# Normalised key tiles written once over 128 partitions and placed by DMA, and the queries' logarithm stored by residue

## The chip, the cores and the metric

The kernel runs on all 8 cores of one Trainium2 chip. Each core computes one of the eight batch entries, the program is the same on every core, and the cores do not exchange data. The metric is the device time of the slowest core in microseconds (us). The kernel is written by hand: every engine (TensorE for matmuls, here PE; VectorE, here DVE; ScalarE, here ACT; GpSimd, here POOL; SyncE, here SP) has its own list of instructions, and semaphores order them against each other.

## What is computed

The reference is a two-layer encoder trunk. What matters for this change is its first half, for a sequence of 2048 tokens and a width of 1024:

```
h = rmsnorm(x, norm_mix_g[l])
proj = einsum('bsd,de->bse', h, w_in[l])            # 1024 -> 4352
qa, ka, va, qb, kb, vb, ga, gb = split(proj, ...)
qa = rmsnorm(qa.reshape(B, S, 8, 64), qnorm_a_g[l])  # 8 heads of 64, norm per head
ka = rmsnorm(ka.reshape(B, S, 8, 64), knorm_a_g[l])
qb = rmsnorm(qb.reshape(B, S, 8, 64), qnorm_b_g[l])  # 8 query heads
kb = rmsnorm(kb.reshape(B, S, 2, 64), knorm_b_g[l])  # 2 key heads
ya = dilated_mixer(qa, ka, va, ...)   # windows (128,1), (512,4), (2048,16)
yb = banded_attention(qb, kb, vb, ...) # +-128 tokens, with a sink logit
```

Then come a gated merge of the two branches, a SwiGLU block and a small per-layer embedding term, which the change leaves alone.

## The kernel before

**Layout.** Activations lie transposed: the 1024 features in 8 chunks of 128 partitions, the tokens along the free axis, in four stretches of 512 tokens (n = 0 to 3). The dilated branch works on heads in four pairs (c = 0 to 3). A pair's two heads share one 128-partition tile: head 0 on partitions 0 to 63 (U0), head 1 on 64 to 127 (U1).

**Units.** A projection of 128 output features for 512 tokens is a "unit" (`qk_unit`). It consists of eight matmuls into a PSUM bank (L1129), a square on ACT into `sq` (L1307), one matmul with a block-diagonal matrix of ones that sums the squares of each head (L1150), a logarithm and an exponential on ACT which make the reciprocal root in `scr` (L1315, L1317), and on DVE the product bank x gain x `scr`, written in bf16 (L1408). There are 16 query units and 16 key units of the dilated branch in a layer (`q_unit`, `k_unit`), and 16 query and 4 key units of the banded branch (`qb_unit`, `kb_unit`), so 52 in a layer and 104 in the program.

**Where the keys go.** The score matmuls contract over all 128 partitions. So that head 0's scores see only head 0's keys, there are two key buffers for each of two pair buffers, `kbuf[b][0]` and `kbuf[b][1]`; the first holds head 0's keys on partitions 0 to 63 and zeros on the others, the second the reverse. They lie in the space of the residual tile, and the program calls them X. The banded branch's `kb[0]` and `kb[1]` lie in the tile G. A key unit therefore ends in two DVE instructions of 64 partitions each, which read the two halves of the bank and write the two buffers.

**Where the queries go.** `qv_` holds the queries of a pair by residue of the position modulo 16: element 128 r + 32 n + s is token 512 n + 16 s + r. The DVE product of a query unit reads both its inputs with a stride of 16 elements (16 runs of 32) and writes runs of 32.

**The attention steps.** One pair is 40 steps. A step's `front` is a bank of scores on PE (L1170), an exponential on ACT (L1325) and a product with the bias table on DVE (L1435); its `back`, three steps later, is the product with the values on PE (L1188). Sums are copied or added by DVE (L1442, L1450), turned into reciprocals by ACT (L1332, L1336) and applied by DVE (L1458). Between the steps the program puts the matmuls of the next pair's units, a few at each step by a budget (`Fill`, `weave`), so the units for pair c + 1 are computed under the steps of pair c. When pair c + 1 begins, what is left of them is issued first (`fill.drain`). The first pair's units are computed ahead (`upfront`). Pair 0 runs with the units of pair 1 and eight value units, pair 1 with those of pair 2 and the four `kb` units, pair 2 with those of pair 3 and four value units of the banded branch, pair 3 with eight `qb` units.

**Order.** The order on each engine is that of the list `plan`; each engine goes through it and takes its own parts. The first front of a pair waits for the pair's last unit (`done`, the semaphore that its DVE product raises). SP issues the stores of values to a scratch tensor (`vscr<-X`, L1634) and their loads back in three arrangements (`G<-vscr`, L1645), the loads and stores of x, and nothing else in the plan; it stops at each wait in the plan's order. POOL issues the weight loads (L1558), each when a ring slot has been read for the last time.

Of the kernel before, what the change touches and what calls it, by code (L numbers as in the profile page):

```python
# [18 lines left out]
EPS = 1e-6  # L19
NEG = -30000.0  # L20
NVL = 36
# [33 lines left out]
def build(n_layers=2):  # L55
# [26 lines left out]
    with ExitStack() as stack:  # L82
# [12 lines left out]
        skf = sb("skf", [128, 8], F32)  # L95
        vecs = sb("vecs_s", [128, 2 * NVL], F32)
# [17 lines left out]
        make("usq", "rs")  # L114
        make("nsq")
# [219 lines left out]

        def qk_unit(l, key, wcol, width, n, gcol, dst, banks, stat, ready):
            u = dict(l=l, n=n, gcol=l * NVL + gcol, dst=dst)

            def mm(k):
                def f():  # L340
                    if k == 0:
                        u["bank"] = take(banks())
                    s = slot_of[key]
                    put("mm", bank=u["bank"], k=k, lhsT=W3(s, 8, width)[:, k, wcol:wcol + 128], rhs=hc(k, n), h=h_tok(k, n), w=w_at[key])
                    if k == 7:
                        h_gate[n] = w_gate[s] = u["bank"]["full"]
                        si = rot("sq", range(4))
                        u["si"], u["sq"] = si, tick("usq")
                        put("usq", u=u, gate=sq_gate[si])
                return f  # L350

            def fin():
                ri = rot("scr", range(4))
                u["ri"], u["gate"], u["rs"], u["stat"], u["ready"] = ri, scr_gate[ri], tick("rs"), take(stat()), ready()
                sq_gate[u["si"]] = u["stat"]["full"]
                scr_gate[ri] = u["bank"]["free"]
                u["done"] = u["bank"]["free"]
                put("ufin", u=u)
            return [(0.216, mm(k)) for k in range(8)], (0.216, fin), u
# [741 lines left out]
        def tensor(e):  # L1101
# [8 lines left out]
            for it in plan:  # L1110
# [40 lines left out]
                elif kind == "front":  # L1151
                    st = it["st"]
                    if "pair" in st:
                        l_, c_ = st["pair"]
                        if new(pair_units[l_][c_][-1]["done"]):
                            e.wait_ge(*at(pair_units[l_][c_][-1]["done"]))
                        if new(clr_x[l_][c_ % 2]):
                            e.wait_ge(*at(clr_x[l_][c_ % 2]))
                    else:
                        l_ = st["branch_b"]  # L1160
                        for u in (kb_units[l_][st["kt"] // 4], qb_units[l_][st["b"] // 4][-1]):
                            if new(u["done"]):
                                e.wait_ge(*at(u["done"]))
                        if new(clr_kb[l_]):
# [108 lines left out]
        def scalar(e):  # L1273
# [7 lines left out]
            for it in plan:  # L1281
# [26 lines left out]
                elif kind == "ufin":  # L1308
# [6 lines left out]
                    e.activation(out=scr[ri][:, :], in_=psb[stat["b"]][:, :], func=AF.Ln, bias=64.0 * EPS).then_inc(sem[stat["free"][0]], 1)  # L1315
# [54 lines left out]
        def vector(e):  # L1370
# [11 lines left out]
            for it in plan:  # L1382
# [13 lines left out]
                elif kind == "ufin":  # L1396
# [6 lines left out]
                    for rows, out, tr in u["dst"]:  # L1403
                        i0, i1 = psb[u["bank"]["b"]][rows, :], scr[u["ri"]][rows, :]
                        if tr:
                            i0 = i0.rearrange("p (s r) -> p r s", r=16)
                            i1 = i1.rearrange("p (s r) -> p r s", r=16)
# [200 lines left out]
        def sync(e):  # L1608
# [20 lines left out]
            for it in plan:  # L1629
                kind = it["kind"]  # L1630
                if kind == "vfin":
# [80 lines left out]
```

## Time and profile before

| | |
|---|---|
| median of 3 runs | 2247.37 us (2247.36 to 2248.51) |
| the profiled execution | 2246.46 us |
| its span (slowest core, core 2) | 2244.9 us |
| spans of the 8 cores | 2240.0 to 2244.9 us |
| mean granted TensorE clock of the cores | 0.981 to 0.987 |
| PE matmul busy | 2071.9 us (92%) |
| DVE busy | 1145.6 us (51%) |
| ACT busy | 945.4 us (42%) |
| POOL busy | 186.7 us (8%) |

The span is the time from the first to the last instruction of the core; 1.6 us of the profiled execution lie outside it. A share of busy time is an average over stages of different kinds: the two stages with the dilated attention lie at 84 to 286 us and at 1183 to 1391 us, and the rest is mostly dense matmul. A granted clock of 1.0 stands for 2.4 GHz; the lower level is 1.2 GHz, and a matmul of 512 columns then takes 0.63 instead of 0.38 us from start to end.

### The profile page before, as it was taken

What the parts mean: (1) busy time and instruction counts of PE and PEld (TensorE: products, weight loads), DVE (VectorE), ACT (ScalarE), POOL (GpSimd) and SP (SyncE); (2) the same over time, 40 slices, a digit from 0 to 9 for tenths busy, and PEclk for the clock granted to TensorE, in tenths of its full rate; (3) what the DMA queues carried; (4) which work ended last, traced back from release to release, by engine and by line L of the source; (5) the groups of instructions that cost most, each with busy time, mean ns of one, the idle gap of its engine ahead of it and who ended that gap; (6) DMA issues with size and microseconds to landing.
All of it is one profiled execution on the core that took longest, in us unless ns stands there. A gap on an engine that the chain in (4) does not pass through costs nothing.

```text
span 2244.9 us, 33321 instructions; the slowest of 8 cores (2240.0 to 2244.9 us)
## 1 busy us (share of the span) xinstructions
PE 2071.9 (92%) x10702; PEld 1016.7 (45%) x10912; DVE 1145.6 (51%) x1931; ACT 945.4 (42%) x1527; POOL 186.7 (8%) x201
## 2 busy tenths in 40 slices
PE   5888879899999999999988887798999999999998
PEld 1555534344444444444446564243444444444443
DVE  3788876555421221126856887755554112211376
ACT  4688995444311001113656889834523110011232
POOL 4110000010110001000130100000000100010000
PEclk8999999999999999999999999999999999999999
DMA  8641341474644304431253423344535722062113
GB/s 232 109 60 33 54 113 20 57 132 57 94 61 57 38 1 52 66 38 28 99 104 76 53 48 56 86 57 57 113 46 86 94 30 32 1 89 29 29 35 135
DMA packets 235073, 149.23 MB, mean 66 GB/s; under 512 B 88795, under 2 KB 212859, under 8 KB 234875
## 3 DMA queue, kind: packets, MB, share of 16 engines
q0 software_dynamic: 152240, 85.01, 30.1%
q1 hardware_dynamic: 82668, 62.09, 9.3%
q8 instruction: 96, 1.57, 0.3%
q14 instruction: 69, 0.57, 0.1%
HBM read 211.07 MB, written 21.00 MB: 103 GB/s over the span
## 4 chain that ended last, share of the span: by engine, by line
PE 80%; ACT 8%; issue 5%; DVE 4%; DMA 2%; ACTq 0%; SPq 0%; another core or an unknown queue 0%; DVEq 0%; POOLq 0%
PE ps L1224 27%; PE ps L1129 14%; PE ps L1237 13%; PE ps L1199 5%; PE ps L1249 4%; PE ps L1210 4%; PE ps L1188 3%; PE ps L1170 3%; ACT YP L1325 2%; PE ps L1140 2%; PE ps L1119 1%; ACT G L1332 1%; ACT scr L1315 1%; PE ps L1258 1%; DMA X<-x 1%
## 5 line engine op out<-in xcount | busy, mean ns | idle before, releaser
L1224 PE MATMUL ps<-hT,ring 128*128 128x512 bf16 x2760 | 605.8, 379 | 3.0
L1129 PE MATMUL ps<-hT,ring 128*128 128x512 bf16 x1777 | 473.1, 387 | 29.9 <-ACT scr L1343 13.2
L1224 PEld LDWEIGHTS ps<-hT,ring 128*128 128x128 bf16 x2816 | 275.6, 98 | 332.2
L1351 ACT ACTIVATE scr<-ps 128x512 f32<-128x512 f32 x176 | 95.5, 595 | 629.9 <-PE ps L1224 618.2
L1325 ACT ACTIVATE YP<-ps 128x512 bf16<-128x512 f32 x504 | 290.3, 591 | 157.7 <-PE ps L1170 153.9
L1515 DVE TENSOR_TENSOR G<-ps,scr 128x512 bf16<-128x512 f32 x176 | 113.3, 686 | 465.7 <-PE ps L1224 443.2
L1237 PE MATMUL ps<-G,YP 128*128 128x512 bf16 x1380 | 303.7, 379 | 1.5
L1129 PEld LDWEIGHTS ps<-hT,ring 128*128 128x128 bf16 x1856 | 182.3, 99 | 199.4 <-issue 43.3
L1435 DVE TENSOR_TENSOR YP<-YP,Ebuf 128x512 bf16<-128x512 bf16 x504 | 203.6, 420 | 105.2 <-ACT YP L1325 101.9
L1188 PE MATMUL ps<-YP,G 128*128 128x256 bf16 (+2 forms) x1072 | 195.2, 272 | 33.2 <-DVE YP L1435 15.4
L1237 PEld LDWEIGHTS ps<-G,YP 128*128 128x128 bf16 x1408 | 137.7, 98 | 166.2
L1522 DVE TENSOR_TENSOR X<-ps,X 128x512 f32<-128x512 f32 x128 | 87.3, 690 | 177.1 <-PE ps L1237 170.1
L1394 DVE SCALAR_TENSOR_TENSOR hT<-X,vd,scr 128x512 bf16<-128x512 f32 x192 | 129.3, 746 | 64.1 <-ACT scr L1300 64.0
L1188 PEld LDWEIGHTS ps<-YP,G 128*128 128x128 bf16 x1080 | 92.6, 100 | 125.8 <-issue 63.2
L1408 DVE SCALAR_TENSOR_TENSOR X<-ps,vd,scr 128x512 bf16<-128x512 f32 (+1 forms) x128 | 106.4, 833 | 77.2 <-ACT scr L1317 76.5
L1170 PE MATMUL ps<-X 128*128 128x128 bf16 (+1 forms) x896 | 128.0, 249 | 13.3 <-ACT YP L1325 10.5
L1343 ACT ACTIVATE scr<-ps 128x512 f32<-128x512 f32 x128 | 75.7, 597 | 130.8 <-PE ps L1129 120.7
L1290 ACT ACTIVATE hT<-X 128x2048 bf16<-128x2048 f32 x48 | 89.6, 1899 | 90.7 <-DVE X L1508 42.1
L1249 PE MATMUL ps<-hT,ring 128*128 128x512 bf16 x499 | 119.6, 379 | 0.7
L1210 PE MATMUL ps<-G,ring 128*128 128x512 bf16 x500 | 113.3, 379 | 1.1 <-DMA ring<-w_out 0.5
L1558 POOL DMA_DIRECT2D ring<-w_in x66 | 58.1, 888 | 607.7 <-PE ps L1129 370.2
L1140 PE MATMUL ps<-ring,hT 128*128 128x256 bf16 (+1 forms) x768 | 90.5, 256 | 7.7 <-ACT sq L1307 5.7
(89 smaller groups left out, 1799.6 us busy)
## 6 DMA issues: line engine op xcount, KB each, us to landing
ring<-w_in POOLq DMA_DIRECT2D x42, 512.0 KB, 9.2
X<-x SPq DMA_DIRECT2D x16, 1024.0 KB, 17.5
YP<-w_ffn_down POOLq DMA_DIRECT2D x8, 1408.0 KB, 18.8
ring<-w_ffn_gate POOLq DMA_DIRECT2D x20, 512.0 KB, 8.2
ring<-w_ffn_up POOLq DMA_DIRECT2D x20, 512.0 KB, 9.9
ring<-w_out POOLq DMA_DIRECT2D x8, 1024.0 KB, 11.3
xscr<-X SPq DMA_DIRECT2D x8, 1024.0 KB, 4.2
X<-xscr SPq DMA_DIRECT2D x8, 1024.0 KB, 14.6
```

Of the source, the lines that this page charges most:

```text
L1129: mm = e.matmul(psb[bank["b"]][:, :], lhsT=it["lhsT"], rhs=it["rhs"], start=(k == 0), stop=(k == 7))
L1140: mm = e.matmul(it["out"], lhsT=it["lhsT"], rhs=it["rhs"], start=(it["k"] == 0), stop=(it["k"] == 7))
L1170: mm = e.matmul(psb[bank["b"]][:, c0:c1], lhsT=lhsT, rhs=rhs, start=True, stop=True)
L1188: mm = e.matmul(oap(psb[bank["b"]][:, :]), lhsT=lhsT, rhs=P[st["ps"]][:, c0:c1], start=(it["first"] and j == 0), stop=(st["last"] and end) ...
L1210: mm = e.matmul(psb[bank["b"]][:, :], lhsT=it["lhsT"], rhs=it["rhs"], start=(k == 0), stop=(k == 7))
L1224: mm = e.matmul(psb[bank["b"]][:, :], lhsT=it["W"][:, wi, k, it["mi"] * 128:(it["mi"] + 1) * 128], rhs=hc(k, n), start=(k == 0), stop=(k = ...
L1237: mm = e.matmul(psb[bank["b"]][:, :], lhsT=WD[:, k, m2 * 128:(m2 + 1) * 128], rhs=hid[:, it["n"], k, :], start=(k == 0), stop=(k == 10))
L1249: mm = e.matmul(psb[bG["b"]][:, :], lhsT=it["W"][:, k, it["mi"] * 128:(it["mi"] + 1) * 128], rhs=hc(k, n), start=(k == 0), stop=(k == 7))
L1325: e.activation(out=P[st["ps"]], in_=psb[bank["b"]][:, :], func=AF.Exp).then_inc(sem[bank["free"][0]], 1)
L1394: e.scalar_tensor_tensor(out=hc(c, n), in0=xc(c, n), scalar=vd[:, it["col"] + c:it["col"] + c + 1], in1=scr[ri][:, :], op0=ALU.mult, op1=A ...
L1435: e.tensor_tensor(out=pv, in0=pv, in1=ev, op=ALU.mult).then_inc(sem["pm"], 1)
L1515: e.tensor_tensor(out=hid[:, n, it["fi"], :], in0=psb[bank["b"]][:, :], in1=scr[it["ris"][n]][:, :], op=ALU.mult).then_inc(sem[bank["free" ...
```

## The change

Three things are changed.

1. Every key unit (20 in a layer, 40 in all) writes its product once, with all 128 partitions, into one of four new staging tiles `ktmp`. A new plan item `kplace` lets SP wait for that write and issue two DMAs from SBUF to SBUF, of 64 partitions x 512 bf16 (64 KB) each, into the two key buffers. Each raises semaphore `kd0` to `kd3` of its staging tile by 16. The staging tile is chosen when the unit is created, not when it runs: the `kb` units of a layer are created first, so that `kb` unit n and key unit n of every pair use `ktmp` n.
2. The DVE product of a key unit waits until the DMAs that read its staging tile the last time have landed, and the first front of a pair (and of the banded branch) waits for the landing of the pair's key DMAs in addition to the old wait.
3. For the query units of the dilated branch, the logarithm on ACT reads the PSUM bank with a stride of 16 and writes `scr` by residue, so the DVE product reads `scr` in a row. The bank is still read by DVE with a stride of 16.

```
@@ qk_unit
-            u = dict(l=l, n=n, gcol=l * NVL + gcol, dst=dst)
+            u = dict(l=l, n=n, gcol=l * NVL + gcol, dst=dst, keys=None)
+            if len(dst) == 2:
+                u["kt"] = rot("kt", range(4))
+                u["dst"] = [(ALLP, ktmp[u["kt"]][:, :], False)]
...
                 u["done"] = u["bank"]["free"]
+                if "kt" in u:
+                    u["ready"] = [*(u["ready"] or ()), *([kt_at[u["kt"]]] if kt_at[u["kt"]] else [])]
+                    kt_at[u["kt"]] = u["keys"] = tick(f"kd{u['kt']}", 32)
                 put("ufin", u=u)
+                if "kt" in u:
+                    put("kplace", u=u, parts=[(to, ktmp[u["kt"]][rows, :]) for rows, to, _ in dst])
@@ tensor, front of a pair
+                        for u in pair_units[l_][c_]:
+                            if new(u["keys"]):
+                                e.wait_ge(*at(u["keys"]))
@@ scalar, ufin
-                    e.activation(out=scr[ri][:, :], in_=psb[stat["b"]][:, :], func=AF.Ln, bias=64.0 * EPS).then_inc(sem[stat["free"][0]], 1)
+                    ssq = psb[stat["b"]][:, :]
+                    dst = scr[ri][:, :]
+                    if u["dst"][0][2]:
+                        ssq = ssq.rearrange("p (s r) -> p r s", r=16)
+                        dst = dst.rearrange("p (r s) -> p r s", r=16)
+                    e.activation(out=dst, in_=ssq, func=AF.Ln, bias=64.0 * EPS).then_inc(sem[stat["free"][0]], 1)
@@ vector, ufin
-                            i1 = i1.rearrange("p (s r) -> p r s", r=16)
+                            i1 = i1.rearrange("p (r s) -> p r s", r=16)
@@ sync
+                if kind == "kplace":
+                    u = it["u"]
+                    e.wait_ge(*at(u["done"]))
+                    for to, src in it["parts"]:
+                        e.dma_start(out=to, in_=src).then_inc(sem[f"kd{u['kt']}"], 16)
```

What this does to the order on the engines is shown at three places. The line numbers of the changed kernel are higher by 12 to 27.

**DVE, pair 1 of layer 0**, from the first query unit's product on. Before:

```order
L1408 SCALAR_TENSOR_TENSOR X<-ps5,vd,scr0 128x16x32
L1442 COPY X<-ps2 128x16x32
L1435 TENSOR_TENSOR YP<-YP,Ebuf 128x512 x2
L1442 COPY X<-ps3 128x16x32
L1435 TENSOR_TENSOR YP<-YP,Ebuf 128x512
L1458 TENSOR_TENSOR YP<-X,G 64x4x128
L1408 SCALAR_TENSOR_TENSOR X<-ps6,vd,scr1 64x512 x2
L1435 TENSOR_TENSOR YP<-YP,Ebuf 128x512
L1458 TENSOR_TENSOR YP<-X,G 64x4x128
L1442 COPY X<-ps2 128x16x32
L1435 TENSOR_TENSOR YP<-YP,Ebuf 128x512 x2
L1408 SCALAR_TENSOR_TENSOR G<-ps4,vd,scr2 64x512 x2
```

The same stretch of DVE in the changed kernel:

```order
L1430 SCALAR_TENSOR_TENSOR X<-ps5,vd,scr0 128x16x32
L1464 COPY X<-ps2 128x16x32
L1457 TENSOR_TENSOR YP<-YP,Ebuf 128x512 x2
L1464 COPY X<-ps3 128x16x32
L1457 TENSOR_TENSOR YP<-YP,Ebuf 128x512
L1480 TENSOR_TENSOR YP<-X,G 64x4x128
L1430 SCALAR_TENSOR_TENSOR ktmp0<-ps6,vd,scr1 128x512
L1457 TENSOR_TENSOR YP<-YP,Ebuf 128x512
L1480 TENSOR_TENSOR YP<-X,G 64x4x128
L1464 COPY X<-ps2 128x16x32
L1457 TENSOR_TENSOR YP<-YP,Ebuf 128x512 x2
L1430 SCALAR_TENSOR_TENSOR ktmp0<-ps4,vd,scr2 128x512
```

Nothing has moved; two rows of 64 partitions twice have become one of 128 partitions, and the key unit and the `kb` unit behind it both write `ktmp0`.

**SP, from the last key units of pair 2 in layer 0** (the keys of pair 3), in the changed kernel. Before, the same stretch is rows of L1645 alone.

```order
L1657 DMA X<-ktmp2 64x512 x2
L1672 DMA G<-vscr 128x4x128
L1672 DMA G<-vscr 64x128
L1672 DMA G<-vscr 128x3x128
L1672 DMA G<-vscr 64x128
L1657 DMA X<-ktmp3 64x512 x2
```

Each pair of key DMAs stands between the groups of value loads, which are 4 DMAs here, and a group behind a key unit now waits for that unit's product.

**PE, the first front of pair 1 in layer 0**, with what it waits for. Before:

```order
L1188 MATMUL ps2<-YP,G 128x2x4x32 [waits s_pm]
L1188 MATMUL ps2<-YP,G 128x2x4x32
L1170 MATMUL ps0<-X 128x128 [waits s_free6,s_clr,s_free0]
L1170 MATMUL ps0<-X 128x128
```

In the changed kernel:

```order
L1205 MATMUL ps2<-YP,G 128x2x4x32 [waits s_pm]
L1205 MATMUL ps2<-YP,G 128x2x4x32
L1187 MATMUL ps0<-X 128x128 [waits s_free6,s_kd0,s_kd1,s_kd2,s_kd3,s_clr,s_free0]
L1187 MATMUL ps0<-X 128x128
```

The order is the same, and the front waits for four semaphores more. Behind it on PE stand the unit matmuls of the next pair and the backs of the pair that ends.

## Rows read from the trace of the kernel before

**Rows 1.** The page: busy time, share of the span, instructions.
```profile
PE 2071.9 (92%) x10702; PEld 1016.7 (45%) x10912; DVE 1145.6 (51%) x1931; ACT 945.4 (42%) x1527; POOL 186.7 (8%) x201
```

**Rows 2.** Windows, pairs 0 to 2 of layer 0: length, busy PE, PEld, DVE, ACT, POOL, clock, DMA.
```profile
84.00:136.10 52.10, 48.13 (x409) 35.37 (x417) 43.48 (x82) 39.96 (x72) 8.01 (x7) 0.99 0.46 88
136.10:189.90 53.80, 45.98 (x327) 28.28 (x333) 46.81 (x86) 47.06 (x88) 4.39 (x5) 0.95 0.42 52
189.90:238.60 48.70, 41.87 (x417) 30.78 (x425) 41.83 (x82) 41.58 (x77) 2.63 (x3) 1.00 0.24 42
```

**Rows 3.** Groups by shape, DVE and ACT: count, busy us, mean ns, idle before.
```profile
L1408 DVE SCALAR_TENSOR_TENSOR X<-ps,vd,scr 128x512 bf16<-128x512 f32 x64 | 58.6, 916 | 54.2 <-ACT scr L1317 54.0
...
L1408 DVE SCALAR_TENSOR_TENSOR X<-ps,vd,scr 64x512 bf16<-64x512 f32 x64 | 48.0, 750 | 23.0 <-ACT scr L1317 22.5
...
L1490 DVE SCALAR_TENSOR_TENSOR scr<-scr,ps 128x512 f32<-128x512 f32 x64 | 43.9, 685 | 72.1 <-PE ps L1199 71.3 <-ACT scr L1343 0.5
```

**Rows 4.** The same view of ACT.
```profile
L1315 ACT ACTIVATE scr<-ps 128x512 f32<-128x512 f32 x104 | 61.9, 595 | 18.0 <-PE ps L1150 13.1 <-remote 4.4
```

**Rows 5.** Chain of waits, pair 1 of layer 0: start, us, DVE pieces of L1408.
```profile
148.47 0.44 DVE X L1408
...
180.78 1.09 DVE X L1408
```

**Rows 6.** The same in layer 1.
```profile
1253.87 0.44 DVE X L1408
...
1286.24 1.08 DVE X L1408
```

**Rows 7.** The page, DMA issues: count, KB each, median us from issue to landing.
```profile
G<-vscr SPq DMA_DIRECT2D x56, 128.0 KB, 2.6
vscr<-X SPq DMA_DIRECT2D x32, 128.0 KB, 2.0
```

**Rows 8.** Timeline at the first pair of layer 0: start, us, instruction, idle before.
```profile
80.75 2.67 PE L1140 MATMUL ps<-ring,hT 128*128 128x256 bf16 x23 [0.74 <-ACT sq L1307]
...
82.43 1.51 DVE L1408 SCALAR_TENSOR_TENSOR X<-ps,vd,scr 64x512 bf16<-64x512 f32 x2 [1.46 <-ACT scr L1317]
...
84.31 0.38 PE L1170 MATMUL ps<-X 128*128 128x128 bf16 x3 [0.89 <-DVE X L1408]
```

**Rows 9.** Timeline of SP's queue at the same place.
```profile
84.74 0.96 SPq L1634 DMA_DIRECT2D vscr<-X  x2
87.28 5.27 SPq L1645 DMA_DIRECT2D G<-vscr  x9
```

**Rows 10.** Timeline of PE at the first pair of layer 1.
```profile
1194.89 0.61 PE L1188 MATMUL ps<-YP,G 128*128 128x128 bf16 x3 [4.62 <-DMA G<-vscr]
```

**Rows 11.** Timeline of DVE and of PE where pair 1 of layer 0 begins.
```profile
131.95 1.51 DVE L1408 SCALAR_TENSOR_TENSOR X<-ps,vd,scr 64x512 bf16<-64x512 f32 x2 [0.66 <-ACT scr L1317]
...
136.09 0.64 PE L1170 MATMUL ps<-X 128*128 128x128 bf16 x3
```

**Rows 12.** Timeline of DVE and of PE where pair 3 of layer 0 begins.
```profile
236.21 1.51 DVE L1408 SCALAR_TENSOR_TENSOR X<-ps,vd,scr 64x512 bf16<-64x512 f32 x2 [0.54 <-ACT scr L1317]
...
238.62 0.38 PE L1170 MATMUL ps<-X 128*128 128x128 bf16 x3
```

**Rows 13.** The same where pair 3 of layer 1 begins.
```profile
1341.24 1.51 DVE L1408 SCALAR_TENSOR_TENSOR X<-ps,vd,scr 64x512 bf16<-64x512 f32 x2 [0.19 <-ACT scr L1317]
...
1343.65 0.38 PE L1170 MATMUL ps<-X 128*128 128x128 bf16 x3
```

**Rows 14.** Landing of the value loads L1645 issued from 234 to 236 us.
```profile
DMA to landing us min/median/max: 9.5/9.7/10.0
```

**Rows 15.** Landing of the value stores L1634 issued from 1182 to 1184 us.
```profile
DMA to landing us min/median/max: 6.1/6.8/7.4
```

**Rows 16.** Timeline, pair 1 of layer 0: a `kb` product, and PE's longest idle.
```profile
152.60 1.51 DVE L1408 SCALAR_TENSOR_TENSOR G<-ps,vd,scr 64x512 bf16<-64x512 f32 x2
...
186.16 0.56 PE L1150 MATMUL ps<-sq,cst_b 128*128 128x512 bf16 x1 [2.21 <-ACT sq L1307]
```

More of the change, by code:

```diff
@@ L95, in build @@
         skf = sb("skf", [128, 8], F32)
+        ktmp = [sb(f"ktmp{i}", [128, 512], BF16) for i in range(4)]
         vecs = sb("vecs_s", [128, 2 * NVL], F32)
@@ L114, in build @@
         make("usq", "rs")
+        make(*[f"kd{i}" for i in range(4)])
         make("nsq")
@@ L333, in norm_b @@
             scr_gate[ri] = ("hn", h_at[n] + 8)
+        kt_at = [None] * 4
         def qk_unit(l, key, wcol, width, n, gcol, dst, banks, stat, ready):
-            u = dict(l=l, n=n, gcol=l * NVL + gcol, dst=dst)
+            u = dict(l=l, n=n, gcol=l * NVL + gcol, dst=dst, keys=None)
+            if len(dst) == 2:
+                u["kt"] = rot("kt", range(4))
+                u["dst"] = [(ALLP, ktmp[u["kt"]][:, :], False)]
             def mm(k):
@@ L1163, in tensor @@
                                 e.wait_ge(*at(u["done"]))
+                            if new(u["keys"]):
+                                e.wait_ge(*at(u["keys"]))
                         if new(clr_kb[l_]):
@@ L1630, in sync @@
                 kind = it["kind"]
-                if kind == "vfin":
+                if kind == "kplace":
[3 more added lines that the diff above has]
+                        e.dma_start(out=to, in_=src).then_inc(sem[f"kd{u['kt']}"], 16)
+                elif kind == "vfin":
                     vi, vh, tp = it["vi"], it["vh"], it["tp"]
```

## The prediction

> **What bounds the kernel now.** The page comes first. PE is busy for 92% of the span, DVE for 51% [rows 1], so over the whole program work taken from DVE is worth nothing by itself. The change touches only the units of the projections, so I read the stages where these run. The windows of the pairs show something else than the page: in pair 1 PE, DVE and ACT are each busy for 46 to 47 of 53.8 us, in pair 2 for about 42 of 48.7, and no engine is full; in pair 0 PE has 48.1 of 52.1 us at the full clock [rows 2]. So pair 0 is PE's, and pairs 1 and 2 are set by the chain that hops between three engines. There DVE's work counts where the chain of waits passes through it. In pair 1 of layer 0 that chain passes through L1408 in eight pieces (five units), the first at 148.47 and the last at 180.78 [rows 5]; in layer 1 in seven pieces (four units), from 1253.87 to 1286.24 [rows 6]. In pair 0 it has no piece of L1408, in pair 2 two of 0.17 us.
>
> **What is removed.** A DVE product costs 750 ns with 64 partitions as with 128: the group of 64-partition products has a mean of 750, and 32 of the 64 in the 128-partition group are `qb` units at the same 0.75, which leaves (58.6 - 32 x 0.75) / 32 = 1.08 us for a query unit with its strides [rows 3]. So each of the 40 key units saves 0.75, 30.0 us in all. Of the query product's extra 0.33 us the row L1490 tells which input causes it: it reads PSUM with a stride and takes 685 ns, like its neighbours that don't [rows 3]. I take the strided read of `scr` as the whole of it: 32 x 0.33 = 10.6 us, from zero to that. DVE goes from 1145.6 to about 1105.
>
> On the chain the pieces are worth less. In pair 1 of layer 0 three units lose 0.75 each, one the 0.65 of it that is on the chain, the query unit 0.33: 3.2 us. In layer 1: 3 x 0.75 + 0.33 = 2.6. With pair 2's two pieces, 6.1 us. That is the most that comes from the chain as it stands, since others lie close behind where three engines are at 87%; I count three quarters, 4.6 us, and zero to 6.1 as bounds.
>
> **What the logarithm costs.** ACT's L1315 takes 595 ns [rows 4]; 32 of the 104 now read PSUM with a stride. No row has this on ACT. Below, zero, as for DVE's strided PSUM read; above, 0.33 each as for the stride on `scr`, 10.6 us of ACT, of which pair 1's and pair 2's 16 could count, 5.3 us. A gain is excluded, since the instruction does nothing less. I take zero, by the nearest row, L1490.
>
> **What a key transfer costs.** Its product ends 0.75 earlier than the second product did. I take 0.1 us for SP to start. Two issues in a row take 0.96 us [rows 9], so I put the second 0.6 behind the first. The value stores of 84.74 and 85.34 let SP go on at 87.28, so the second landed after 1.94; the medians are 2.0 and 2.6 [rows 7]. Undisturbed, keys are there 0.1 + 0.6 + 1.95 = 2.65 us after their product. Under weight loads it is longer: value stores of 256 pieces of 512 B landed after 6.8 us instead of 2.0 [rows 15], 0.019 us more for each piece; value loads of up to 512 pieces of 256 B after 9.7 instead of 2.6 [rows 14], 0.014. A key unit's two DMAs have 128 pieces of 1 KB: 1.8 to 2.4 more, so 4.75 us after the product.
>
> The Trainium skill has a rule against this count, in "DMA: Bandwidth & Descriptors", Queues, rings and completion order: an engine serves queues in turn, but drains a whole packet of some 9 to 17 descriptors before it switches. By it a small transfer pays for the weight queue's packets and not for its own few pieces. It belongs to the first rival below. The rows of this case do not separate the two counts, since no small transfer stands alone under load.
>
> **Where PE waits for keys.** There are eight handovers, four in each layer.
> - *First pair, layer 0.* The products end at 82.43 + 0.75 = 83.2, keys land at 85.85, and the front ran at 84.31 [rows 8]: 1.5 us later. Pair 0 is PE's own, so all of it counts. PE's matmuls before it end at 83.42, so it idles for 2.4 us; after an idle of 2.21 us at 186.16 its matmuls started at the lower level, 0.56 instead of 0.38 us [rows 16]. I add 1.0 for this, from 0 to 2.
> - *First pair, layer 1.* The same lateness, but PE then waits 4.62 us for value loads [rows 10], which the key DMAs ahead of the value stores delay by nothing, since the casts come 0.75 earlier. Zero; if that cover were gone, 2.5.
> - *Pair 1.* The product ends at 132.7, keys land at 135.35 undisturbed or 137.4 under load, and the front ran at 136.09 [rows 11]. QB's weight load has just begun. I take 0.5, from 0 to 1.3, and the same in layer 1.
> - *Pair 2.* No weights move; the kd waits pass. Zero in both layers.
> - *Pair 3.* Two weight loads are in flight and value loads take 9.7 us [rows 14]. Product end 236.96, landing 241.7, front before 238.62 [rows 12]: 3.1 late. In layer 1 the product ends at 1342.0, landing 1346.75, front 1343.65 [rows 13]: 3.1. DVE had about 0.75 us of backlog there (the second product), which is worked off meanwhile: 2.35 each, 4.7 together. Bounds: 0.3 each, if undisturbed, and 8.0 each.
>
> **The staging wait.** In pair 1 the `kb` unit writes the tile that the key unit before it has just filled, so DVE stops until that landed. At 148.47 the key product begins; it ends at 149.2, its keys land at 151.9 and DVE is at the `kb` unit at 152.60 - 0.75 = 151.85 [rows 5, 16]. Behind it stand DVE's table products, and ACT and PE wait for these. Near zero, up to 1 us; of the eight such places I find four this tight, and take 1.0 us in all, from 0 to 2. SP's value loads behind a key DMA are issued up to 3 us later; they are for the next pair, tens of us ahead, and cost nothing.
>
> **The sum.** -4.6 (chain) + 1.0 (staging) + 1.5 + 1.0 (first pair) + 1.0 (pair 1, both layers) + 4.7 (pair 3) + 0 (logarithm) = +4.6 us. The profiled execution had 2246.46 us, 0.9 below the median of 2247.37, so 2251.1 on its terms and 2252.0 against the median. A measurement of this kernel tells about 0.2%, 4.5 us, from no change; the forecast stands on that edge.
>
> **Rivals.**
> *Keys land like the value loads.* Under load the wait does not depend on the transfer's size. For it: both loads issued in that stretch took 9.5 to 10.0 us, and the second has only 64 pieces [rows 14]; against: it stood in one queue behind the first. The packet rule of the Trainium skill (same page and section) would push this way. Keys at 236.96 + 0.7 + 9.7 = 247.4, 8.7 late, 8.0 with the backlog; two times 5.65 more than forecast: 2263. Chance 0.15.
> *Faster, by the clock.* With DVE relieved, PE does not idle for 2.2 us in front of 186.16 and its like in layer 1 and stays at the full level. The mean clock of pair 1 is 0.95 [rows 2], which is 5.4 of 53.8 us at half level and 2.7 us lost; I give this stretch 1.7 of it, in each layer. Full chain gain 6.1 + 3.4, less staging 1.0, first pair 1.5 and 0.6 at pair 3 undisturbed: -6.4, so 2241. Against: that idle is ended by ACT's square, and ACT has no less work. [...] Chance 0.15.
> *It does not reach the time.* Key DMAs slip in at 2.65 us everywhere, and the chain gain pays for the first pair: -4.6 + 1.0 + 1.5 + 0.6 = -1.5, so 2246. For it: the pieces are few beside a weight load's. Chance 0.25.
> The forecast has 0.45, with a range of its own from 2248 to 2257.
>
> **Numbers.** Range 2242 to 2262: the outer halves of the first two rivals are left out, 0.15. Slower by over 0.2% (above 2251.9): the first rival and about two thirds of the forecast, 0.44. Faster (below 2242.9): the clock rival and a remainder of the third, 0.17. Within: 0.39.
>
> **What would show it.** L1430 with no 64-partition group and a mean of 0.75 us for queries too; ACT's logarithm at 595 ns. PE's first front of pair 3 waiting for a key DMA, ending 4.7 us after the product (9.7: the first rival; 2.7: the third). A wait of 1.5 us at the first front of layer 0, and none that matters in layer 1. DVE waiting for a key DMA before `kb` units. The windows of pair 1 shorter by 2 to 3 us, of pair 3 later by as much. It would be wrong if pair 1 did not shorten, or if the stall at pair 3 were made up by ACT and DVE, which are not full there either.

## The result: 0.4% slower, and the profile after

| | before | after |
|---|---|---|
| median of 6 runs each | 2247.36 us | 2257.47 us |
| ratio to before | | 1.0042, 95% interval 1.0029 to 1.0055 |
| span of the slowest core | 2244.9 us | 2255.9 us |
| spans of the 8 cores | 2240.0 to 2244.9 us | 2247.0 to 2255.9 us |
| mean granted clock | 0.981 to 0.987 | 0.976 to 0.984 |

The changed kernel is slower, by 9.4 us by the ratio and 10.1 us by the medians. With either kernel some executions are longer because the cores of a whole die have a lower clock, 2499.5 us in one of the six after; the ratios leave them out. The page of the changed kernel, its busy times and its chain of work by engine:

```profile
PE 2090.1 (93%) x10912; PEld 1020.6 (45%) x10912; DVE 1103.5 (49%) x1891; ACT 945.4 (42%) x1527; POOL 186.7 (8%) x201
PE 81%; ACT 8%; issue 5%; DMA 3%; DVE 3%; ACTq 0%; SPq 0%; POOL 0%; DVEq 0%; POOLq 0%
```

DVE has 42.1 us less than in [rows 1], ACT exactly as much. So the work went away as the change says. PE's busy time can't be compared with [rows 1], where 210 of its 10912 records are missing. Below are the groups by shape (count, busy us, mean ns, idle before, and who ended it):

```profile
L1430 DVE SCALAR_TENSOR_TENSOR X<-ps,vd,scr 128x512 bf16<-128x512 f32 x64 | 48.0, 750 | 65.1 <-ACT scr L1339 65.0
L1430 DVE SCALAR_TENSOR_TENSOR ktmp<-ps,vd,scr 128x512 bf16<-128x512 f32 x40 | 30.0, 750 | 31.7 <-ACT scr L1339 27.4 <-DMA X<-ktmp 4.4
L1337 ACT ACTIVATE scr<-ps 128x512 f32<-128x512 f32 x104 | 61.9, 595 | 19.4 <-PE ps L1162 19.0
```

The 64 query units' products take 750 ns each (the strided ones fell from 1.08 us), the 40 key units' products 30.0 us instead of 60.0, and the logarithm with its strided PSUM read still takes 595 ns as in [rows 4]. What PE waited for tells the rest. The list of waits of the changed kernel, on engine PE (total us, times, longest):

```profile
PE ps L1187 <- DMA X<-ktmp: 25.4, 6, 7.5
PE ps L1205 <- DVE YP L1457: 12.8, 20, 1.3
PE ps L1205 <- DVE X L1464: 3.1, 5, 0.9
PE ps L1205 <- DMA G<-vscr: 1.6, 1, 1.6
```

The same view of the kernel before has these rows for the same instructions (L1188 is now L1205, L1170 is L1187, L1435 is L1457, L1442 is L1464, L1408 is L1430):

```profile
PE ps L1188 <- DVE YP L1435: 15.4, 23, 1.3
PE ps L1188 <- DVE X L1442: 11.6, 15, 1.2
PE ps L1188 <- DMA G<-vscr: 4.6, 1, 4.6
PE ps L1170 <- DVE YP L1435: 4.3, 6, 1.5
PE ps L1170 <- DVE X L1408: 1.8, 2, 0.9
```

Two things are to be seen. PE's waits for DVE in these rows fell from 33.1 us (15.4 + 11.6 + 4.3 + 1.8) to 15.9, about half of it where a back waits for DVE's copy of the sums (11.6 to 3.1). And a new wait of 25.4 us for the key DMAs has come, in six places. The timeline of PE shows them:

```profile
86.25 0.38 PE L1187 MATMUL ps<-X 128*128 128x128 bf16 x3 [2.75 <-DMA X<-ktmp]
140.48 0.59 PE L1187 MATMUL ps<-X 128*128 128x128 bf16 x3 [3.57 <-DMA X<-ktmp]
246.96 0.59 PE L1187 MATMUL ps<-X 128*128 128x128 bf16 x3 [7.51 <-DMA X<-ktmp]
1194.20 0.59 PE L1187 MATMUL ps<-X 128*128 128x128 bf16 x3 [2.78 <-DMA X<-ktmp]
1204.56 0.60 PE L1205 MATMUL ps<-YP,G 128*128 128x128 bf16 x3 [1.63 <-DMA G<-vscr]
1249.28 0.59 PE L1187 MATMUL ps<-X 128*128 128x128 bf16 x3 [2.80 <-DMA X<-ktmp]
1353.96 0.58 PE L1187 MATMUL ps<-X 128*128 128x128 bf16 x3 [6.02 <-DMA X<-ktmp]
```

Each row of L1187 is the first front of a pair, and the row of L1205 a back that waits for values; pair 2 is missing in both layers, as its keys were in time. After five of the six waits for keys the matmuls run at the lower clock level (0.58 or 0.59 us instead of 0.38); after the one at 246.96 they do so until 251.48. Pair 3 of layer 0 is the worst. Its timeline around the last key product:

```profile
233.22 1.76 POOL L1580 DMA_DIRECT2D ring<-w_in  x2 [80.77 <-PE ps L1141]
...
237.37 0.89 POOL L1580 DMA_DIRECT2D ring<-w_in  x1 [2.39 <-PE ps L1152]
237.72 0.75 DVE L1430 SCALAR_TENSOR_TENSOR ktmp<-ps,vd,scr 128x512 bf16<-128x512 f32 x1 [0.19 <-ACT scr L1339]
...
238.54 1.10 SPq L1657 DMA_DIRECT2D X<-ktmp  x2
```

SP issues 0.07 us after the product's end. The two key DMAs land 6.9 and 7.7 us after their issue, and at the first pair, where no weights move, in 1.9 and 2.1. From issue to landing of the two at 238.54:

```profile
DMA to landing us min/median/max: 6.9/7.3/7.7
```

What the DMA queues carried from 236 to 245 us (packets, MB, share of the 16 engines):

```profile
q0 software_dynamic: 2079, 1.05, 104.7%
q1 hardware_dynamic: 101, 0.09, 3.7%
```

POOL's weight loads (q0) fill the 16 engines, while the keys and value loads (q1) get a small share.

To see where time goes stage by stage, here is the time from one pair's first front to the next, in us, the median of the 8 cores, read from the timelines. "Pair 3 to layer 1" runs from the first front of pair 3 in layer 0 to that of pair 0 in layer 1, the three columns behind it are of layer 1:

```
               start  pair 0  pair 1  pair 2  pair 3 to layer 1  pair 0  pair 1  pair 2
before          83.3    51.8    53.9    48.7      944.0            56.0    54.1    48.5
after           85.7    53.6    52.9    53.1      947.6            54.1    52.0    52.4
no placing      83.4    49.1    50.9    46.1      942.2            50.7    50.8    46.2
keys first      83.3    49.5    50.5    48.5      945.3            49.8    50.3    49.1
```

The pair column includes the stall at its end: in the changed kernel pair 2 is 4.4 us longer in layer 0 and 3.9 in layer 1, since pair 3's first front waits. The last two rows are experiments below. The differences of "after" add up to 11.1 us; the span of the slowest core grew by 11.0, the median of the eight spans by 12.0 (2242.5 to 2254.5). So nearly all of it lies in these columns.

### The profile page after: what moved, and what is told of

Same layout as the page of the kernel before. It is cut to its first block, busy times and chain, and to the rows that moved or that the text cites. A ratio compares the mean times of both kernels' runs of the same rounds, so it can differ in the third digit from the quotient of the medians.

```text
span 2255.9 us, 33679 instructions; the slowest of 8 cores (2247.0 to 2255.9 us)
## 1 busy us (share of the span) xinstructions
PE 2090.1 (93%) x10912; PEld 1020.6 (45%) x10912; DVE 1103.5 (49%) x1891; ACT 945.4 (42%) x1527; POOL 186.7 (8%) x201
## 4 chain that ended last, share of the span: by engine, by line
PE 81%; ACT 8%; issue 5%; DMA 3%; DVE 3%; ACTq 0%; SPq 0%; POOL 0%; DVEq 0%; POOLq 0%
PE ps L1241 27%; PE ps L1141 15%; PE ps L1254 13%; PE ps L1216 5%; PE ps L1227 5%; PE ps L1266 4%; PE ps L1187 3%; PE ps L1205 3%; ACT YP L1347 2%; PE ps L1152 2%; DMA ring<-w_in 1%; ACT G L1354 1%; DMA X<-ktmp 1%; PE ps L1131 1%; ACT scr L1337 1%
## 5 line engine op out<-in xcount | busy, mean ns | idle before, releaser
L1241 PE MATMUL ps<-hT,ring 128*128 128x512 bf16 x2816 | 608.8, 379 | 0.0
L1141 PE MATMUL ps<-hT,ring 128*128 128x512 bf16 x1856 | 493.2, 390 | 26.4 <-ACT scr L1365 13.2
L1457 DVE TENSOR_TENSOR YP<-YP,Ebuf 128x512 bf16<-128x512 bf16 x504 | 204.9, 420 | 138.4 <-ACT YP L1347 135.7
L1205 PE MATMUL ps<-YP,G 128*128 128x128 bf16 (+2 forms) x1080 | 198.0, 273 | 19.2 <-DVE YP L1457 12.8
L1187 PE MATMUL ps<-X 128*128 128x128 bf16 (+1 forms) x896 | 129.3, 251 | 38.7 <-DMA X<-ktmp 25.4
L1205 PEld LDWEIGHTS ps<-YP,G 128*128 128x128 bf16 x1080 | 94.2, 100 | 107.6 <-issue 43.9
L1266 PE MATMUL ps<-hT,ring 128*128 128x512 bf16 x512 | 120.9, 379 | 0.0
L1187 PEld LDWEIGHTS ps<-X 128*128 128x128 bf16 x896 | 80.1, 120 | 53.0 <-issue 49.0
```

What stands on the lines that cost most here:

```text
L1141: mm = e.matmul(psb[bank["b"]][:, :], lhsT=it["lhsT"], rhs=it["rhs"], start=(k == 0), stop=(k == 7))
L1187: mm = e.matmul(psb[bank["b"]][:, c0:c1], lhsT=lhsT, rhs=rhs, start=True, stop=True)
L1205: mm = e.matmul(oap(psb[bank["b"]][:, :]), lhsT=lhsT, rhs=P[st["ps"]][:, c0:c1], start=(it["first"] and j == 0), stop=(st["last"] and end) ...
L1241: mm = e.matmul(psb[bank["b"]][:, :], lhsT=it["W"][:, wi, k, it["mi"] * 128:(it["mi"] + 1) * 128], rhs=hc(k, n), start=(k == 0), stop=(k = ...
L1266: mm = e.matmul(psb[bG["b"]][:, :], lhsT=it["W"][:, k, it["mi"] * 128:(it["mi"] + 1) * 128], rhs=hc(k, n), start=(k == 0), stop=(k == 7))
L1457: e.tensor_tensor(out=pv, in0=pv, in1=ev, op=ALU.mult).then_inc(sem["pm"], 1)
```

## The experiments

All ratios are to the kernel before, run on the same chip. A change of 0.001 is 2.25 us.

**The logarithm and the strides alone**, on the kernel before.

```
-  e.activation(out=scr[ri][:, :], in_=psb[stat["b"]][:, :], func=AF.Ln, ...)
+  e.activation(out=dst, in_=ssq, func=AF.Ln, ...)          # by residue for queries
-  i1 = i1.rearrange("p (s r) -> p r s", r=16)
+  i1 = i1.rearrange("p (r s) -> p r s", r=16)
```

> The kernel before with the third part of the change alone: the query units' logarithm writes by residue and their product reads it in a row; keys are written by two products as before. Theory A (the loss comes from waits for key transfers): ratio 0.998 to 1.000 against the kernel before, DVE's busy time about 10.6 us lower with the query product at 0.75 us, the logarithm at 0.595 us. Theory B (the strided read of PSUM costs ScalarE time, and the three engines of pairs 1 and 2 feel it): ratio 1.001 to 1.003 and L1315 above 0.6 us on average.

Measured: 0.9996 (0.9986 to 1.0006). DVE's query products take 750 ns and ACT's logarithm 595, so PSUM's stride costs neither engine anything. Taking 11.4 us from DVE here (1145.6 to 1134.2) changes the time by something between 3 us less and 1.3 us more, and PE's wait for L1442's copy stays at 11.5 us. What the change gains or loses comes from the keys; no run has the keys' part without this one.

**No placing**: the key units write their product once into staging and nothing reads it; the key buffers stay zero. No key DMA, and no wait for one.

```
-                if "kt" in u:
-                    put("kplace", u=u, parts=[(to, ktmp[u["kt"]][rows, :]) for rows, to, _ in dst])
-  e.memset(kbuf[n][u][z, :], 0.0)
+  e.memset(kbuf[n][u][:, :], 0.0)
```

> The changed kernel without the placing DMAs and every wait for them: each key unit writes its staging tile once, nobody reads it, and the key buffers are cleared whole, so the scores are made of zeros (the attention's result is left out; every instruction of the other engines runs). It gives what the lighter VectorE is worth alone. Theory A: ratio 0.996 to 0.998, 4 to 9 us faster than the kernel before (the sum counted 4.6 of at most 6.1 us on the chain), so that the placing costs 14 to 19 us. Theory B (VectorE's time is not on the path at all, three engines take it up): 0.999 to 1.000. That the scores are zeros could also move the granted clock; its mean tells.

Measured: 0.9900 (0.9882 to 0.9917), 2228.3 us. So the lighter DVE is worth 1.0%, some 22 us where I had expected 4 to 9, and the placing costs 1.42%, 32 us: changed kernel 1.0042 less 0.9900. In the table above every pair is 2.3 to 5.3 us shorter than before, also pairs 0 and 2, in which the chain of waits had next to no piece of L1408. The list of PE's waits in this kernel:

```profile
PE ps L1202 <- DVE YP L1454: 12.4, 22, 1.3
PE ps L1202 <- DVE X L1461: 2.8, 4, 0.9
PE ps L1202 <- DMA G<-vscr: 1.0, 1, 1.0
```

L1461 is the copy of the sums (L1442 before): 2.8 us instead of 11.6. The halved key product shortened the waits for what stood behind it on DVE. The kernel before shows it in pair 2 of layer 0, where the copy can't start until both products of a key unit are done:

```profile
212.55 1.51 DVE L1408 SCALAR_TENSOR_TENSOR X<-ps,vd,scr 64x512 bf16<-64x512 f32 x2 [0.81 <-ACT scr L1317]
214.09 0.69 DVE L1442 COPY X<-ps 128x512 f32<-128x512 f32 x1
...
215.15 0.38 PE L1188 MATMUL ps<-YP,G 128*128 128x128 bf16 x4 [0.98 <-DVE X L1442]
```

Taken wait by wait in the stages of the dilated attention, on the slowest core of the kernel before, 18.1 us of PE's waits for DVE (22 waits) end at a key unit's product or at an instruction that stands behind one without a gap on DVE. Of the 11.6 us for L1442's copies these are 8.8 in 11 waits, and none of the others stands behind a query product with strides. Without placing the 18.1 us are 2.0. So the trace says why the keys' products count and the queries' do not: only 1.7 us of waits, for L1435, stand behind a strided query product.

The rest of the 22 us is in part the clock. The whole-run means hide it (0.982 to 0.987, as before), but pair 1 of layer 1 shows it, on core 1 of the kernel before and then on core 1 without placing:

```profile
1238.50:1293.80 55.30, 46.50 (x334) 0.95 0.38 51
```

```profile
1224.23:1275.04 50.81, 43.65 (x335) 1.00 0.47 57
```

PE is busy 2.9 us less with the same work. Length times the missing part of the granted clock, for the three pairs of both layers that the table covers, is 8.6 us before and 1.7 without placing (sums of the medians of the cores). A smaller piece is the wait for value loads at the first pair of layer 1, 1.0 us instead of 4.6; no run prices it. The scores of this kernel come from zeros, but the last experiment below has cores as fast with the keys in place.

**The last key unit of each pair and of `kb` direct**: units with n = 3 write their two halves themselves, 8 units in all; 32 stay placed by DMA.

```
-            if len(dst) == 2:
+            if len(dst) == 2 and not (wcol is not None and gcol == 25 and n == 3):
```

> The changed kernel, but the last key unit (n = 3) of each of the four pairs is written by two products straight into the key buffers as before, 8 units of 40; the other 32 are staged and placed by DMA. Theory A (the loss is PE's wait for the last keys at the handovers, 25.4 us in the changed kernel's profile): these waits go to below 1 us in all, and the time falls from 1.0042 to 0.997 to 1.000 of the kernel before. Theory B (more transfers slow the weight loads and the value loads, whoever waits): at 80% of the key transfers, the ratio stays at 1.003 or above.

Measured: 0.9951 (0.9936 to 0.9965), 2240.14 us, faster than both kernels, and than the 0.997 to 1.000 that I expected. PE waits for no key. A wait of 5.2 us for value loads at the first pair of layer 1 has taken their place:

```profile
PE ps L1205 <- DMA G<-vscr: 5.2, 1, 5.2
```

Eight transfers of 40 carried 20 of the placing's 32 us, for 8 products of 0.75 us.

**The weights after the keys**: the weight loads that go into the slots freed at the end of pairs 0 and 2 wait until that pair's last keys have landed. Nothing else is changed.

```
-  segs.append(weave(s0) + [(0.0, lambda l=l: wdone(("A", l, 1)))])
+  segs.append(weave(s0) + [(0.0, lambda l=l: wdone(("A", l, 1), pair_units[l][1][-1]["keys"]))])
...
+                    if new(it["keys"]):
+                        e.wait_ge(*at(it["keys"]))
```

> The changed kernel, but the weight loads that are released at the end of the unit segments of pairs 0 and 2 wait on GpSimd until the keys of the last unit have landed. Nothing else is changed. Theory A (weight loads in flight hold the key transfers): the keys of pair 3 land 2.0 us after issue instead of 7.3 and 5.9, PE's wait there falls from 7.5 and 6.0 us to 1.5 to 2.5, those of pair 1 to about 2; the ratio falls from 1.0042 to 1.000 to 1.002. Theory B (the long landing is the fixed cost of the queue at that place, or the value loads ahead of them): landing stays at 5 us or more and the ratio at 1.003 or above.

Measured: 0.9955 (0.9940 to 0.9970), 2240.17 us. PE's wait for keys, and then the timeline at the first front of pair 3 in layer 0:

```profile
PE ps L1187 <- DMA X<-ktmp: 11.7, 6, 3.1
```

```profile
231.87 0.75 DVE L1430 SCALAR_TENSOR_TENSOR ktmp<-ps,vd,scr 128x512 bf16<-128x512 f32 x1 [0.19 <-ACT scr L1339]
...
236.72 0.38 PE L1187 MATMUL ps<-X 128*128 128x128 bf16 x3 [3.11 <-DMA X<-ktmp]
```

The front follows the product's end by 4.1 us instead of 8.5, and the key waits fall from 25.4 to 11.7 us. All 40 keys still go by DMA. At pair 3 of layer 0 they land 3.1 to 3.3 us after issue, not the 2.0 of an undisturbed transfer. The 20 us saved are more than the 13.7 us of waits. Part of the rest is the clock: on this core the matmuls run at 0.38 behind the waits at the first pairs and at pair 1, while behind those at pair 3 most still take 0.59 to 0.63. What made the transfers dear was the weight loads beside them.

**Only sixteen rows placed**: per key unit one DMA of 16 partitions instead of two of 64, so 16 pieces of 1 KB instead of 128; the rest of the key buffers is zero.

```
-  parts=[(to, ktmp[u["kt"]][rows, :]) for rows, to, _ in dst]
+  parts=[(to[0:16, :], ktmp[u["kt"]][0:16, :]) for rows, to, _ in dst[:1]]
```

> The changed kernel, but a key unit places only 16 of 128 partitions with one DMA (16 pieces of 1 KB instead of 128), the rest of the buffers is cleared; so most of the keys are left out. It asks what the landing under weight loads depends on. Count by pieces (the prediction's): 1.9 us plus 16 x 0.019 = 2.2 us at pair 3, PE waits there for about 1 us. Queue rule (a small transfer waits for what the weight queue has in hand, whatever its size): landing stays at 5 to 8 us at pair 3, as with 128 pieces (7.3 and 5.9), and PE waits for 5 us or more.

Measured: 1.0021 (0.9998 to 1.0044), 2252.46 us. PE's first front of pair 3 in layer 0, and then the landing of the one DMA issued at 232.55:

```profile
239.76 0.58 PE L1189 MATMUL ps<-X 128*128 128x128 bf16 x3 [6.30 <-DMA X<-ktmp]
```

```profile
DMA to landing us min/median/max: 7.0/7.0/7.0
```

An eighth of the pieces, and it lands after 7.0 us, where the two before took 6.9 and 7.7. What is saved is the second DMA, issued 0.5 us later and 0.7 later to land; PE's key waits are 20.9 us instead of 25.4, and the kernel is some 0.2% faster than the changed one, within the intervals. The delay is set by the other transfers and not by its own size.

**Staging tiles in turn**: a unit takes its tile when its product is put in the order, so the `kb` unit no longer follows a key unit into the same tile.

```
-                u["kt"] = rot("kt", range(4))
+                u["kt"] = None          # at creation
...
+                    u["kt"] = rot("kt", range(4))    # ahead of put("ufin", u=u)
```

> The changed kernel with the staging tiles given out in the order of use, so that a banded key unit no longer writes the tile that the key unit ahead of it has just filled. Theory A: VectorE's four waits for key transfers (4.4 us in the changed kernel's profile) are gone and pair 1 of each layer is 1 to 2.5 us shorter; the whole is 2 to 4 us faster than the changed kernel, a ratio of 1.0025 to 1.0035 to the kernel before. Theory B (the waits lie where VectorE would wait for ScalarE anyway): 1.004 as the changed kernel.

Measured: 1.0045 (1.0032 to 1.0058). DVE's waits for key DMAs (4.4 us in 4 places in the changed kernel) are gone, and the time is the same, as theory B had it; PE's key waits are 27.3 us. The same edit together with the direct units:

> The last key unit of each pair written directly (as in the kernel that had 0.9951) and the staging tiles in the order of use. In that kernel's profile VectorE no longer waits for a transfer, so both theories expect no more than 1 us from the second edit: 0.994 to 0.9955. A larger gain would mean that waits under the profile's threshold add up.

Measured: 0.9960 (0.9944 to 0.9975), where the direct units alone had 0.9951. The staging waits were worth nothing.

**The value stores first.** The 5.2 us at the first pair of layer 1 look like the price of a weight load that runs beside the value stores. On top of the last kernel, the load into that slot waits until the stores have landed:

```
-            wdone(("A", l, 0))
+            wdone(("A", l, 0), [t for t in vst_at if t])
```

> As the one before, and the weight load that is released when the first pair's units are done waits on GpSimd until the last value stores have landed. Theory A (that load holds the value stores at the start of layer 1: 7 us to landing, and TensorE then waits 4.6 to 5.2 us for value loads): stores land after about 2 us, the wait goes, and the first pair of layer 1 takes about 51 us from first front to first front instead of 55 to 58: 3 to 6 us faster, ratio 0.992 to 0.9935. Theory B (the later weight load is itself waited for): 0.995 or slower.

Measured: 0.9959 (0.9943 to 0.9975). And on the kernel before, alone:

> The kernel before with that one edit alone, the weight load behind the value stores. It prices this edit by itself. Theory A: 3 to 6 us faster than before, ratio 0.997 to 0.999, with TensorE's wait of 4.6 us for value loads gone. That would also say that some 5 of the 22 us by which the kernel without placing was faster come from its value stores having slipped ahead of the weight load. Theory B: 1.000.

Measured: 1.0009 (0.9993 to 1.0025). Waits of the two kernels, in this order:

```profile
PE ps L1206 <- DMA G<-vscr: 3.9, 1, 3.9
```

```profile
PE ps L1188 <- DMA G<-vscr: 4.2, 1, 4.2
```

The wait shrinks by 1.3 and by 0.4 us and nothing comes of it. With the stores let through, the value loads behind them meet the weight load instead: in the kernel before with this edit the last two stores land after 1.8 us instead of 6.1 and 7.4, and the first loads after 3.6 to 7.9 instead of 2.2 to 2.6. That the weight load delays the stores was right; that this is worth time was not.

**Keys before queries**: in every pair the key unit comes ahead of the query unit of the same n, so the last keys start their way one unit earlier. All keys are placed by DMA.

```
-  s_ += [q_unit(l, ("A2", l), (c - 2) * 128, 512, c, n, dbank, sbank),
-         k_unit(l, ("A2", l), 256 + (c - 2) * 128, 512, c, n, dbank, sbank)]
+  s_ += [k_unit(l, ("A2", l), 256 + (c - 2) * 128, 512, c, n, dbank, sbank),
+         q_unit(l, ("A2", l), (c - 2) * 128, 512, c, n, dbank, sbank)]
```

> The changed kernel with key units ahead of query units in every segment and in the first pair, so that the keys of n = 3 are ready one unit (some 4 to 6 us) earlier and the unit that ends last is a query unit, which needs no transfer. All 40 keys are staged. Theory A (what is lost at the handovers is the latency from the last key product to the first front): PE's waits for key DMAs fall from 25.4 us to under 6, with what is left at pair 3, and the ratio from 1.0042 to 0.991 to 0.995, between the kernel with direct last keys (0.995) and the one without placing (0.990). Theory B (weight loads hold the keys until they have landed themselves, at whatever time they are issued): pair 3 keeps 3 to 5 us of wait in each layer and the ratio is 0.996 to 1.000.

Measured: 0.9940 (0.9889 to 0.9990), 2235.61 us, four of its executions between 2233.6 and 2235.6. It is the fastest kernel here by its median that computes everything, faster than the kernel before and the changed one. Only pair 3 still waits:

```profile
233.13 0.59 PE L1187 MATMUL ps<-X 128*128 128x128 bf16 x3 [3.54 <-DMA X<-ktmp]
...
1329.39 0.38 PE L1187 MATMUL ps<-X 128*128 128x128 bf16 x3 [3.46 <-DMA X<-ktmp]
```

**And without the last two waits**, in two ways. The first holds the weights back as above (until the last keys, now those of the unit before the last, have landed), the second lets the last key unit of pair 3 write directly, in both layers.

```
-  segs.append(weave(s0) + [(0.0, lambda l=l: wdone(("A", l, 1)))])
+  segs.append(weave(s0) + [(0.0, lambda l=l: wdone(("A", l, 1), pair_units[l][1][-2]["keys"]))])
```

> As the one before, and the weight loads released at the end of the segments of pairs 0 and 2 wait until the last keys have landed. Theory A: nothing is left to wait for, PE's waits for key DMAs under 1 us in all, ratio 0.990 to 0.993, the fastest of all that compute everything. If keys first has already removed the waits, both kernels are equal within 0.1%.

```
-            if len(dst) == 2:
+            if len(dst) == 2 and not (wcol is not None and gcol == 25 and n == 3 and key[0] == "A2" and wcol == 384):
```

> e9_keys_first with one edit more: the last key unit (n = 3) of pair 3 writes its two halves itself, two DVE instructions of 64 partitions as in the kernel before, in both layers; the other 38 key units are placed by DMA. In e9 PE still waited for keys only at the first front of pair 3, 3.5 us in each layer. If these two waits are the transfers' last price in the order with keys first, they go (no PE wait on X<-ktmp over 0.5 us), one or two products of 0.75 come back, and the time falls by 3 to 7 us against e9: a ratio to the kernel before of 0.991 to 0.993. Rival: the keys of n = 2, placed under the same weight loads, are as late as those of n = 3; then a wait of about the same size stays at pair 3 and the ratio stays at 0.994. Second rival: the waits go and the time stays, because DVE and ACT make up for such a stall in the steps behind it; then the ratio is 0.994 with no key wait in the trace.

Measured: the first 2252.55 to 2452.08 us in six executions, too far apart for a ratio; the second 0.9991 (0.9953 to 1.0029), one execution at 2223.26 us and the others from 2246.0 up. In neither does PE wait for a key. The spans of the second's profiled execution:

```profile
core 0: 2222.2 us, clock 0.985
core 1: 2216.7 us, clock 0.986
core 2: 2218.1 us, clock 0.985
core 3: 2219.3 us, clock 0.984
core 4: 2247.8 us, clock 0.970
core 5: 2246.0 us, clock 0.972
core 6: 2251.6 us, clock 0.972
core 7: 2247.5 us, clock 0.973
```

Cores 0 to 3 are 23 to 28 us below the 2244.9 of before, and cores 4 to 7 have lost all of it. The loss is in one stretch. Windows of 150 us in a stage of dense matmuls, core 0 and then core 6 (length, busy PE, count, granted clock, DMA share, GB/s):

```profile
420.00:570.00 150.00, 150.00 (x697) 1.00 0.60 90
```

```profile
420.00:570.00 150.00, 150.00 (x573) 0.81 0.49 76
```

Both are busy throughout; 0.19 of 150 us is 28.5 us, about the whole difference. Core 4 has the same from 1500 to 1680 us. In almost every execution of these two kernels some pair of cores shows such a loss in its span and mean clock, with keys first alone one in five, with sixteen rows two in eight, in the kernel before 3 in 52. So the two waits were worth some 9 us on the cores that are free of it (2217 to 2224 us, against 2224 to 2232 with keys first alone), and nothing in the kernel's time, since the slowest core decides. What brings the lower clock on is open: the kernel without placing has no key wait either, and none of its four comparable executions shows it. Its scores come from zeros, though, so it does not settle the matter.

## Why the prediction was right in sign and wrong in its terms

It said 2252.0 us, slower by 4.6, in a range of 2242 to 2262; it is slower by 9.4 to 10.1. The side and the range held. But two terms were missed, by 17 and by 23 us, with opposite signs, and the sum hid it. That the total came out inside the range was luck.

- **"What is removed": right.** DVE 1145.6 to 1103.5, every product 750 ns, `scr`'s stride the whole of the 0.33.
- **"On the chain the pieces are worth less", 4.6 and at most 6.1 us: this step failed.** It was 22 us. I counted the pieces of L1408 that the chain passes through, and called 6.1 the most that could come. But that chain is one path, and the list of waits has all of PE's stops: 18.1 us of them were for key products or for what stands right behind one in DVE's queue, 8.8 of these for L1442's copies. Some 7 us more came from the clock, which the step did not count. Why the chain names so little of it isn't shown. The query products, which the step counted with 0.33 us in pair 1 of each layer, gave nothing that their run can tell. Pair 0 was not "PE's own" either: without placing it is 2.7 us shorter.
- **The logarithm, zero: right,** by its own run (0.9996).
- **"Its product to its keys", 2.65 us undisturbed: right** (2.0 for landing, 0.07 for SP's start, 0.53 for an issue; the first front ran 3.0 us after the product's end).
- **"Under weight loads 1.8 to 2.4 more", by the count of pieces: this step failed too.** At pair 3 it was 8.5 us from the product's end to the front instead of 4.75, and a transfer with an eighth of the pieces landed as late. The first rival was right in its mechanism, that the transfer's own size does not count, and had its size too large: 9.7 us to landing, where 7.3 and 5.9 were measured and the forecast had some 4. Its rule in the Trainium skill, "DMA: Bandwidth & Descriptors", Queues, rings and completion order, that an engine drains a packet of one queue before it serves the next, points to what the runs show: it isn't one's own size that counts.
- **Where PE waits.** Pair 2: zero, right. First pair of layer 0: 1.5 us forecast, the front 2.4 later in the median of cores. Layer 1: zero, right; the two stalls, 2.78 and 1.63, replace one of 4.62 [rows 10]. Pair 1: 0.5 each forecast, waits of 3.57 and 2.80, since the keys land in 3.6 to 5.0 us under `qb`'s weight load and PE now reaches the front earlier. Pair 3: 2.35 each forecast, waits of 7.51 and 6.02. At pair 3 the landing explains most of the miss. The rest is that I measured lateness against the old front's time, and the lighter DVE brought the front itself forward: in layer 0 it could have run 1.0 us after the last key product's end, where before it ran 1.7 us after the first half's. The 0.75 us of backlog that I took off had the wrong sign.
- **The lower clock, 1.0 us in one place: too small.** It follows five of the six waits. The windows of pairs 0 to 2 in layer 0 have 0.95, 0.92 and 0.94, where [rows 2] have 0.99, 0.95 and 1.00:

```profile
86.25:140.48 54.23, 49.16 (x416) 36.36 (x417) 38.39 (x80) 40.05 (x72) 8.01 (x7) 0.95 0.55 98
140.48:193.80 53.32, 47.45 (x333) 28.90 (x334) 37.09 (x73) 46.48 (x87) 4.40 (x5) 0.92 0.42 61
193.80:246.96 53.16, 42.41 (x424) 30.98 (x425) 39.98 (x84) 42.32 (x78) 2.64 (x3) 0.94 0.41 70
```

- **The staging wait, 1.0 us:** it is there in four places, as said, 4.4 us of DVE, and worth nothing.

Priced by the runs: -22 for the lighter DVE, +32 for the placing, +10. The forecast had -4.6 and +9.2. The third rival ("it does not reach the time") had the gain and the cost of the transfers too small, both. The time of the rival "faster, by the clock", 2241, was reached only by kernels that keep the transfers out of the way, and the idle it started from, 2.21 us at 186.16 that ends with ACT's square, never went away: it is at 190.03 in the changed kernel, and at the same place of both layers without placing. Yet the clock did give a part, some 7 of the 22 us. Behind this idle, always 2.21 us, the matmul takes 0.38 us in layer 1 on five cores before and on all eight without placing, in layer 0 on three and on two. So the length of this one idle does not settle the level.

## What to carry to other kernels

Price the work taken from an engine by the waits for everything that stands behind it in its queue, not only by the chain's pieces with its own name. When an edit makes the steps before a handover faster, lateness has to be measured against the new time of the handover. A small transfer that a handover hangs on is to be kept clear of bulk loads, by order: one unit earlier, the bulk load behind it, or the last unit without a transfer; each alone turned this change from 0.4% slower into 0.45 to 0.6% faster than the kernel before. Keys first with either of the other two was not faster still in the kernel's time.

## What was not expected of the hardware

A transfer of 64 KB within SBUF lands after 1.9 to 2.1 us by itself and after 5.8 to 7.7 us while weight loads fill the 16 engines, and 16 KB take as long (7.0 us). A strided read of PSUM costs neither DVE nor ACT anything (750 and 595 ns), while the strided read of `scr` in SBUF made a DVE product take 1.08 us instead of 0.75.

In one profile pairs of cores ran dense matmuls for some 150 us at a granted clock of 0.81 and lost 28 us by it. The Trainium skill, "TensorE: Matmul & The Clock Gate", Seeing it yourself, describes a peak-current limiter that takes the whole die to 13/16 of the clock once three of its cores run dense matmuls. The figure agrees, 0.81, but here all four cores of the die ran them and it took two at a time: cores 6 and 7 at 420 us, with cores 4 and 5 at 1.00 there, and cores 4 and 5 only from 1500.
